# Keys of the second head pair made in the first part of the input projection, and eight weight units of the late stream fetched in the last head pair's period

## The chip, the cores and the metric

The kernel runs on the 8 NeuronCores of one Trainium2 chip, each with TensorE (PE), VectorE (DVE), ScalarE (ACT), GpSimd (POOL), SyncE (SP, which here only issues DMAs) and 16 DMA engines. Every core makes 64 of the 512 rows of the output; the cores exchange nothing. The metric is the device time of the slowest core in microseconds (us). Unless said otherwise, times below are counted from the start of the span of the slowest core, core 5, in one profiled execution.

## What is computed

One layer of a streaming encoder on x of 512 x 2048, float32:

```python
silu_c = silu(c)
mod = silu_c @ w_mod + b_mod            # six vectors of 2048: shift, scale and gate, twice
h = rms_norm(x, g_pre_mix) * (1 + scale_m) + shift_m
p = h @ w_in                            # r, k, v (1024 each), decay 96, iclr 96, gate 256, q_lat 512, kv_lat 256, rope 64
y_rwkv = rwkv7_mixer(p[..., :RWKV_COLS], ...)   # 16 heads of 64: recurrence over 512 tokens
y_mla = mla_mixer(p[..., RWKV_COLS:], ...)      # 8 heads of latent attention, block-causal
o = concat([y_rwkv, y_mla]) @ w_out
x = x + gate_m * rms_norm(o, g_post_mix)
h = rms_norm(x, g_pre_ffn) * (1 + scale_f) + shift_f
x = x + gate_f * rms_norm(conv_ffn(h, ...), g_post_ffn)   # w_up 2048 x 11264, conv of width 3, w_down 5632 x 2048
```

In the mixer each column of p is first mixed with its value at the token before (`mu_shift`); the keys are then scaled by `k_k` and normed per head.

## The kernel before

Features lie on the partitions and tokens along the free axis, 512 to a PSUM bank. Three stages follow each other (`stage_mix`, `stage_attention`, `stage_ffn`); within one, each engine has its own queue written out by hand, and semaphores tie them together. At the end of a stage all engines meet.

**First part of `stage_mix`.** For each of 16 blocks n of 128 features, VectorE sums two rows of `w_mod` (`sum_mod`, L798), ScalarE makes the modulated block of h (`made`), VectorE masks it (L804), and PE's `first_part(n)` multiplies it, in float32, with the block's piece of `w_in` (L1107, L1111). A piece holds the 1280 columns that are needed for the core's own 128 last tokens only (r of all pairs, and the gate's low-rank columns) and 4 x 128 columns needed for all tokens: the two blocks of low-rank columns, k of pair 0 and v of pair 0. Three pieces are in flight, and piece n + 3 waits for `block_used` of block n. The four full-width results stand in banks 7, 0, 1 and 2, the own columns in banks 3 to 6, 320 columns each.

**The keys and values of the later pairs** come from *units* of `w_in`, 512 KB each, four to a head pair (two for the keys, two for the values). For these both h and the weight are split into a rounded part and a remainder: ScalarE rounds the unit (`round_unit`, L605), GpSimd makes the remainder (L581), and PE makes three products per block (`product`, L1134), 24 per unit, 96 per pair of heads. The 96 of pair 1 lie between the first part and pair 0; those of pair p + 2 are spread over the gaps of pair p (`fill`).

**Before pair 0** VectorE, ScalarE and PE work through a chain for it: the mixing with the token before (`shifted`, L783 and L785), the keys' square (L638), the small products (`small`, L1150 to L1155), the tanh and sigmoid steps, the spread of the norms (L1171), and the tiles of pair 0 (L859 to L900).

**Eight pairs** (`pair(p)`), each some 50 us long, hold the recurrence in chunked form. SP loads the `w_mod` rows 32 to 95 meanwhile, three in flight, and in the last two pairs the eight 512 KB units of the query columns (`load_q`). After the last sum of `w_mod` it issues `w_q` (3 MB) and `w_k` (1 MB), which lie over the buffers of the `w_mod` rows.

**The stream.** `w_out`, `w_up` and `w_down` are 148 units of 1 MB in 19 slots: 8 over h (`stream_h`), 3 over the ring of `w_in` units, 8 over the work area. In `stage_attention` SP issues the first 11 units, then others as their places come free; from unit 19 on each waits until PE has used the unit 19 before it (`used`). PE uses the first eight in `project_unit` (L1427, L1430), between the pieces of attention. PE's part of attention begins with the norms' sums (L1529 to L1537) and then needs `w_q` (L1544).

Of the kernel before, what the change touches and what calls it, by code (L numbers as in the profile page):

```python
# [23 lines left out]
P = 128  # L24
D = 2048
T = 512
# [15 lines left out]
PIECE = OWN_COLS + 4 * P  # L42
# [280 lines left out]
UNITS_IN = 4 * KV_STAGES + Q_UNITS  # L323
# [3 lines left out]
def stage_mix(nc, mem, m, d):  # L327
# [12 lines left out]
    with nc.cleanup_on_exit(), ExitStack() as ctx:  # L340
# [76 lines left out]
        OCOLS = OWN_COLS // 4  # L417
# [44 lines left out]
        def stage_unit(f, j):  # L462

            return 4 * (f - 1) + j
# [10 lines left out]
        def _(sp):  # L475
# [88 lines left out]
            for j in (6, 7):  # L564
                load_q(j)

# [30 lines left out]
        def _(act):  # L597
# [37 lines left out]
            def squared_keys(q):  # L635

                act.wait_ge(s["kv"], 2 * q + 1)
# [56 lines left out]
            round_unit(stage_unit(1, 0))  # L694
            act.wait_ge(s["block_used"], KD)
            for n in range(4):
                act.activation(own[:, n * OCOLS:(n + 1) * OCOLS], bank[3 + n][:, 0:OCOLS], ACT.Copy).then_inc(s["own"], 1)
            round_unit(stage_unit(1, 1))
# [7 lines left out]
            round_unit(stage_unit(1, 2))  # L706
# [4 lines left out]
            for f, j in ((1, 3), (2, 0), (2, 1)):  # L711
                round_unit(stage_unit(f, j))
# [63 lines left out]
        def _(dve):  # L776
# [34 lines left out]
            def keys(f):  # L811

                if f:
# [7 lines left out]
                elif f < KV_STAGES:  # L821
                    shifted(k, b_k[:], 8 + f, "kv")
# [121 lines left out]
            values(0)  # L944
# [10 lines left out]
            k_tile(0)  # L955
            b_tile(0)
            r_tile(0)
            own_bonus(0)
            keys(1)
# [100 lines left out]
        def _(pe):  # L1060
# [39 lines left out]
            def first_part(n):  # L1100
# [13 lines left out]
            def product(f, x):  # L1114
# [8 lines left out]
                if f < LAST_STAGE and x % (2 * UNIT_PRODUCTS) == 0:  # L1123
                    pe.wait_ge(s["kv"], 2 * (f - 1) + 1 + x // (2 * UNIT_PRODUCTS))
# [62 lines left out]
            for x in range(6):  # L1187
                product(1, x)
            pe.wait_ge(s["own"], 4)
# [4 lines left out]
            for x in range(6, 24):  # L1194
# [4 lines left out]
            for x in range(24, 36):  # L1199
# [3 lines left out]
            for x in range(36, 44):  # L1203
                product(1, x)
            iclr(0)
            for x in range(44, 56):
                product(1, x)
            spread(0)
            for x in range(56, 72):
                product(1, x)  # L1210
            rk_sum(0)
            for x in range(72, STAGE_PRODUCTS):
# [1000 lines left out]
```

## Time and profile before

| | |
|---|---|
| median of 3 runs | 1136.26 us (1134.61 to 1161.22) |
| profiled execution | 1135.97 us; its slowest core's span 1134.2 us |
| spans of the cores | 1118.0 to 1134.2 us |
| mean granted clock | 0.959 (core 5) to 0.971 |
| PE busy | 1025.1 us, 90% |
| DVE, ACT, POOL busy | 540.9, 306.2, 109.3 us |
| DMA | 310.91 MB, mean 274 GB/s |

Busy time is time within instructions; PE's matmuls are pipelined, so that a busy PE is not one at its peak. The granted clock is the share of TensorE's full clock (2.4 GHz) that it was given. An idle time is put down to what released the engine last. A row "x8" of PE's float32 products stands for four products: each is two instructions.

### The profile page before, as it was taken

The numbers are of one execution on the slowest core, as the hardware profiler recorded it, in microseconds if no ns is written. First come the engines' busy times: TensorE is split into PE (matmuls) and PEld (weight loads), VectorE is DVE, ScalarE is ACT, GpSimd is POOL, SyncE is SP. The second block draws the span as 40 slices with busy tenths as digits, with TensorE's granted clock in tenths as the row PEclk, the third lists the DMA queues.
The fourth block names the chain that finished last, engine by engine and source line by source line (L and its number), as shares of the span: only waits on it lengthen the run. The fifth ranks groups of instructions, "written<-read, shape, count | busy, mean of one in ns | idle before, by whom it ended". The sixth has DMA issues, their size and how long they took to land. (4 is left out here: it accounts for less than half of the span.)

```text
span 1134.2 us, 22107 instructions; the slowest of 8 cores (1118.0 to 1134.2 us)
## 1 busy us (share of the span) xinstructions
PE 1025.1 (90%) x9854; PEld 542.9 (48%) x9854; DVE 540.9 (48%) x875; ACT 306.2 (27%) x596; POOL 109.3 (10%) x53
## 2 busy tenths in 40 slices
PE   4578779999999999899997899979999999999995
PEld 1234336777777776676774474433222222222221
DVE  6666674877878786568688461020111111111002
ACT  3311115434344434243432231111211111111102
POOL 0311102212122120111120000000000000000000
PEclk9889889999999999799999899999999999999998
DMA  9999995347465656445438799998999999999996
GB/s 286 324 323 342 345 342 186 143 178 244 171 212 194 241 184 206 163 166 199 170 135 334 234 339 365 324 354 291 315 342 344 338 340 344 335 341 345 338 341 246
DMA packets 47512, 310.91 MB, mean 274 GB/s; under 512 B 5300, under 2 KB 5300, under 8 KB 15160
## 3 DMA queue, kind: packets, MB, share of 16 engines
q1 hardware_dynamic: 46552, 306.86, 78.5%
q10 hardware_dynamic: 864, 2.62, 0.7%
q8 instruction: 78, 1.28, 0.4%
q14 instruction: 18, 0.15, 0.1%
HBM read 308.41 MB, written 1.05 MB: 273 GB/s over the span
## 5 line engine op out<-in xcount | busy, mean ns | idle before, releaser
L798 DVE CUSTOM_DVE_ANT_0 work<-work,vec 128x2048 f32<-128x2048 f32 x96 | 242.5, 2531 | 43.0 <-DMA work<-in_w_mod 42.9
L1134 PE MATMUL bank<-h_hi,w_parts 128*128 128x512 f32 x512 | 187.9, 431 | 1.8 <-DVE z L785 1.8
L2072 DVE SCALAR_TENSOR_TENSOR ff_conved<-ff_ut,vec,ff_conved 128x64 f32<-128x64 f32 x88 | 24.5, 278 | 302.6 <-ACT ff_conved L2000 302.1
L581 POOL TENSOR_TENSOR w_parts<-w_raw,w_parts 128x1024 fp32r<-128x1024 f32 x32 | 80.8, 2525 | 355.7 <-ACT w_parts L605 355.7
L1134 PEld LDWEIGHTS bank<-h_hi,w_parts 128*128 128x128 f32 x512 | 95.3, 193 | 26.1 <-issue 9.7
L1134 PE MATMUL bank<-h_lo,w_parts 128*128 128x512 f32 x256 | 107.4, 420 | 0.0
L1107 PE MATMUL bank<-piece,work 128*128 128x320 f32 x128 | 50.3, 549 | 38.8 <-DVE work L804 38.8
L1917 PE MATMUL bank<-stream_h,ff_h 128*64 128x512 f32 x328 | 79.3, 604 | 1.7 <-DMA stream_h<-in_w_up 1.6
L1984 ACT ACTIVATE ff_u<-bank 128x512 f32<-128x512 f32 x11 | 6.6, 598 | 246.6 <-PE bank L1923 246.6
L1917 PE MATMUL bank<-work,ff_h 128*64 128x512 f32 x264 | 63.8, 604 | 1.0 <-DMA work<-in_w_up 1.0
L1111 PE MATMUL bank<-work,piece 128*128 128x512 f32 x128 | 60.8, 620 | 0.0
L1107 PEld LDWEIGHTS bank<-piece,work 128*128 128x128 f32 x128 | 28.9, 236 | 62.6 <-DVE work L804 40.3
L1134 PEld LDWEIGHTS bank<-h_lo,w_parts 128*128 128x128 f32 x256 | 49.4, 193 | 11.8 <-issue 3.1
L972 DVE TENSOR_TENSOR z<-bank,con 128x512 f32<-128x512 f32 x40 | 27.7, 692 | 47.9 <-PE bank L1087 47.9
L725 ACT ACTIVATE work<-bank 128x512 f32<-128x512 f32 x40 | 23.9, 599 | 92.3 <-PE bank L1237 72.9
L1917 PEld LDWEIGHTS bank<-stream_h,ff_h 128*64 128x64 f32 x328 | 20.2, 136 | 58.1 <-issue 50.3
L1844 PE MATMUL bank<-work,ff_hid 128*64 128x512 f32 x176 | 41.1, 601 | 4.7 <-DMA work<-in_w_down 3.1
L614 ACT ACTIVATE work<-z,mod,gs 128x512 f32<-128x512 f32 x16 | 13.0, 814 | 115.4 <-DVE gs L928 111.2
L1079 PEld LDWEIGHTS bank<-z 64*64 64x64 f32 x1792 | 32.4, 142 | 24.5 <-issue 15.3
L1923 PE MATMUL bank<-stream_h,ff_h 128*32 128x512 f32 x328 | 43.7, 605 | 0.0
L1079 PE MATMUL bank<-z 64*64 64x64 f32 x1792 | 39.2, 232 | 3.2 <-ACT z L720 3.2
L1111 PEld LDWEIGHTS bank<-work,piece 128*128 128x128 f32 x128 | 26.5, 207 | 28.7 <-issue 27.0
(318 smaller groups left out, 1452.8 us busy)
## 6 DMA issues: line engine op xcount, KB each, us to landing
work<-in_w_mod SPq DMA_DIRECT2D x96, 1024.0 KB, 7.7
stream_h<-in_w_up SPq DMA_DIRECT2D x41, 1024.0 KB, 24.1
work<-in_w_up SPq DMA_DIRECT2D x33, 1024.0 KB, 19.9
work<-in_w_down SPq DMA_DIRECT2D x22, 1024.0 KB, 30.0
w_raw<-in_w_in SPq DMA_DIRECT2D x32, 512.0 KB, 6.3
stream_h<-in_w_down SPq DMA_DIRECT2D x15, 1024.0 KB, 24.9
piece<-in_pieces SPq DMA_DIRECT2D x16, 896.0 KB, 11.8
stream_ring<-in_w_up SPq DMA_DIRECT2D x14, 1024.0 KB, 24.1
```

What stands on the lines that cost most here:

```text
L581: pool.tensor_tensor(m["w_lo"][:, u % 2, :], m["w_raw"][:, u % 2, :], m["w_hi"][:, u % 2, :].bitcast(F32), ALU.subtract).then_inc(s["lo_re ...
L725: act.activation(dst, chunks(b_even), ACT.Copy).then_inc(s["tre"], 1)
L798: dve.tensor_tensor_reduce(buf[:, u % MSLOTS, :], buf[:, u % MSLOTS, :], silu[:], 1.0, vec(m, "b_mod", c), ALU.mult, ALU.add, accum_out=m[ ...
L972: dve.tensor_tensor(crossed(tq), blocks(r_step), on_all(f"m{LEVELS[l]}"), ALU.mult).then_inc(s["t"], 1)
L1079: mm = pe.matmul(out_, lhsT[HALF[h], c, :], rhs[HALF[h], c, :], start=start, stop=start or c >= NCH - 2)
L1107: pe.matmul(bank[3 + j][:, 0:OCOLS], h[:, OWN], w[:, j * OCOLS:(j + 1) * OCOLS], start=n == 0, stop=n == KD - 1)
L1111: mm = pe.matmul(b[:], w[:, at_:at_ + P], h, start=n == 0, stop=n == KD - 1)
L1134: mm = pe.matmul((b_k if j < 2 else b_v)[:], w[:, u % 2, i * P:(i + 1) * P], h[:, k_, :], start=k_ == 0 and n % 3 == 0, stop=k_ == KD - 1 ...
L1844: mm = pe.matmul(bank[c // 2][HALF[c % 2], :], lhs, unit(n)[:, cols(c)], start=first, stop=last)
L1917: pe.matmul(bank[U[g % 2]][HALF[v], :], h2[:, 2 * i + par, HALO:N], unit(n)[:, cols(2 * par + v)], start=i == 0 and par == 0, stop=i == UP ...
L1923: mm = pe.matmul(bank[UH[g % 2]][QUARTER[c], :], h2[:, 2 * i + c // 2, 0:QT], unit(n)[:, cols(c)], start=i == 0, stop=i == UPU - 1)
L2072: dve.scalar_tensor_tensor(out=conved[:, v, j % 4, :], in0=ut[:, v, j % 4, HALO - 1:N - 1], scalar=conv(n, 4 * v + 1), in1=conved[:, v, j ...
```

## The change

1. A fifth block of 128 full-width columns is added to each piece: k of pair 1. Its product goes to bank 6. The own columns now stand in banks 3, 4 and 5 (512, 512 and 256 columns), in three products for four. A piece has 1920 columns instead of 1792.
2. The two `w_in` units with the keys of pair 1 are gone, with their rounding, their remainders and the 48 products on them; the 48 for its values stay, and the steps for pair 0 are placed anew between them.
3. VectorE's order before pair 0: block 26 of the low-rank columns, values of pair 0, block 27, keys of pair 0; and the keys of pair 1 right after `k_tile(0)`.
4. In the last pair's period SP issues the stream's first eight units (over h) before it waits for the last `w_mod` sum, ahead of `w_q` and `w_k`.

```diff
-PIECE = OWN_COLS + 4 * P
+PIECE = OWN_COLS + 5 * P
...
-UNITS_IN = 4 * KV_STAGES + Q_UNITS
+UNITS_IN = 4 * KV_STAGES - 2 + Q_UNITS
...
-        OCOLS = OWN_COLS // 4
+        OCOLS = (slice(0, T), slice(T, 2 * T), slice(2 * T, OWN_COLS))
...
-            return 4 * (f - 1) + j
+
+            return 4 * (f - 1) + j - 2
...
-            for j in range(2):
+            for j in range(2, 4):
                 load_unit(stage_unit(1, j))
             for q in range(2):
                 load_low(q)
-            for j in range(2, 4):
-                load_unit(stage_unit(1, j))
...
+            sp.wait_ge(s["unit_used"], stage_unit(LAST_STAGE, 0))
+            sp.wait_ge(s["h_own"], 1)
+            for n in range(H_SLOTS):
+                load_stream(sp, m, d, n)
+
             sp.wait_ge(s["mod_summed"], MODS)
             sp.dma_start(wq[:], d["w_q"]).then_inc(m["loaded_q"], 16)
             sp.dma_start(wk[:], d["w_k"]).then_inc(m["loaded_k"], 16)
...
-                act.wait_ge(s["kv"], 2 * q + 1)
+                act.wait_ge(s["kv"], 2 * q + 1 if q else 2)
...
-                    shifted(k, b_k[:], 8 + f, "kv")
+                    shifted(k, (b_k, bank[6])[f][:], 8 + f, "kv")
...
+            dve.wait_ge(s["block_used"], KD)
+            shifted(lat2[:], bank[7][:], 26, "lat")
+            values(0)
+            shifted(lat3[:], bank[0][:], 27, "lat")
             keys(0)
-            shifted(lat2[:], bank[7][:], 26, "lat")
-            shifted(lat3[:], bank[0][:], 27, "lat")
             dve.wait_ge(s["gd_turned"], 1)
             for n in range(2):
                 shifted(latg[:, n, :], bank[3][:, n * P:(n + 1) * P], 24 + n, "latg")
-            values(0)
...
             k_tile(0)
+            keys(1)
             b_tile(0)
             r_tile(0)
             own_bonus(0)
-            keys(1)
             values(1)
...
-                for j in range(4):
-                    pe.matmul(bank[3 + j][:, 0:OCOLS], h[:, OWN], w[:, j * OCOLS:(j + 1) * OCOLS], start=n == 0,
+                for j, of in enumerate(OCOLS):
+                    pe.matmul(bank[3 + j][:, 0:of.stop - of.start], h[:, OWN], w[:, of], start=n == 0,
                               stop=n == KD - 1)
-                for j, b in enumerate((b_odd, b_even, b_k, b_v)):
+                for j, b in enumerate((b_odd, b_even, b_k, b_v, bank[6])):
...
-            for x in range(6):
+            for x in range(48, 54):
                 product(1, x)
...
+            pe.wait_ge(s["kv"], 3)
...
-            for n in range(AT_WQ):
+            for n in range(H_SLOTS, AT_WQ):
                 load_stream(sp, m, d, n)
```

SP's queue at the end of the last pair, before. `in_w_mod` are rows of w_mod, `in_w_in` to `q_raw` the query units; what follows the two branches belongs to the attention stage.

```order
L507 DMA work<-in_w_mod 128x2048 [waits mx_mod_summed] x3
L493 DMA q_raw<-in_w_in 128x1024 [waits mx_unit_used] x2
L568 DMA work<-in_w_q 128x6144 [waits mx_mod_summed]
L569 DMA work<-in_w_k 128x2048
L340 UNCONDITIONAL_BRANCH [waits mx_kept]
L1506 UNCONDITIONAL_BRANCH [waits barrier_Pool_Activation_PE_DVE_SP_release]
L1508 DMA z<-in_late 2x512
L1509 DMA work<-in_early 2x528
L1510 DMA work<-in_w_v 128x2048
L1412 DMA stream_h<-in_w_out 128x2048 x8
L1412 DMA stream_ring<-in_w_out 128x2048 x3
```

The same place in the changed kernel:

```order
L508 DMA work<-in_w_mod 128x2048 [waits mx_mod_summed] x3
L494 DMA q_raw<-in_w_in 128x1024 [waits mx_unit_used] x2
L1418 DMA stream_h<-in_w_out 128x2048 [waits mx_h_own,mx_unit_used]
L1418 DMA stream_h<-in_w_out 128x2048 x7
L572 DMA work<-in_w_q 128x6144 [waits mx_mod_summed]
L573 DMA work<-in_w_k 128x2048
L340 UNCONDITIONAL_BRANCH [waits mx_kept]
```

The eight issues of `stream_h` moved from behind `w_v` in the attention stage to a place ahead of `w_q`.

VectorE's queue just before pair 0, before the change: the last tiles of pair 0, and behind them the mixing of the keys and the values of pair 1 (L783, L785).

```order
L859 SCALAR_TENSOR_TENSOR z<-z,vec,bank 128x512
L866 TENSOR_TENSOR z<-z 128x512
L871 SCALAR_TENSOR_TENSOR work<-work,vec,z 128x66
L876 SCALAR_TENSOR_TENSOR z<-z 128x512
L883 SCALAR_TENSOR_TENSOR z<-z 128x512
L890 TENSOR_TENSOR z<-z 128x512
L896 SCALAR_TENSOR_TENSOR z<-z 128x512
L900 TENSOR_TENSOR work<-work 128x66
L904 TENSOR_TENSOR work<-bank,work 128x66
L783 TENSOR_SCALAR z<-bank,omm 128x512
L785 SCALAR_TENSOR_TENSOR z<-bank,vec,z 128x511
```

The same place in the changed kernel, whose lines stand three lines lower:

```order
L862 SCALAR_TENSOR_TENSOR z<-z,vec,bank 128x512
L869 TENSOR_TENSOR z<-z 128x512
L874 SCALAR_TENSOR_TENSOR work<-work,vec,z 128x66
L879 SCALAR_TENSOR_TENSOR z<-z 128x512
L886 SCALAR_TENSOR_TENSOR z<-z 128x512
L893 TENSOR_TENSOR z<-z 128x512
L786 TENSOR_SCALAR z<-bank,omm 128x512
L788 SCALAR_TENSOR_TENSOR z<-bank,vec,z 128x511
L899 SCALAR_TENSOR_TENSOR z<-z 128x512
L903 TENSOR_TENSOR work<-work 128x66
L907 TENSOR_TENSOR work<-bank,work 128x66
```

The keys of pair 1 moved from behind the last tiles of pair 0 to a place between them; PE waits for the tiles of L896 and L900 (L899 and L903) before pair 0.

## Rows read from the trace of the kernel before

**Rows 1.** The page's first two parts: busy time, and traffic in 40 slices.

```profile
PE 1025.1 (90%) x9854; PEld 542.9 (48%) x9854; DVE 540.9 (48%) x875; ACT 306.2 (27%) x596; POOL 109.3 (10%) x53
...
GB/s 286 324 323 342 345 342 186 143 178 244 171 212 194 241 184 206 163 166 199 170 135 334 234 339 365 324 354 291 315 342 344 338 340 344 335 341 345 338 341 246
```

**Rows 2.** Window, first part: us, busy PE, PEld, DVE, ACT, POOL; clock, DMA, GB/s.

```profile
100.00:150.00 50.00, 38.79 (x93) 19.46 (x91) 32.87 (x39) 8.01 (x12) 6.35 (x5) 0.90 1.00 341
```

**Rows 3.** Timeline of VectorE, first part: start, us, operation, idle before.

```profile
157.69 2.35 DVE L798 CUSTOM_DVE_ANT_0 work<-work,vec 128x2048 f32<-128x2048 f32 x1 [2.61 <-DMA work<-in_w_mod]
...
166.29 2.35 DVE L798 CUSTOM_DVE_ANT_0 work<-work,vec 128x2048 f32<-128x2048 f32 x1 [2.57 <-DMA work<-in_w_mod]
```

**Rows 4.** Timeline of PE, end of the first part up to pair 0.

```profile
152.07 4.64 PE L1107 MATMUL bank<-piece,work 128*128 128x320 f32 x8 [3.01 <-DVE work L804]
156.50 4.40 PE L1111 MATMUL bank<-work,piece 128*128 128x512 f32 x8
...
169.31 2.42 PE L1107 MATMUL bank<-piece,work 128*128 128x320 f32 x8 [2.74 <-DVE work L804]
...
177.15 3.60 PE L1111 MATMUL bank<-work,piece 128*128 128x512 f32 x8
...
208.37 0.63 PE L1134 MATMUL bank<-h_hi,w_parts 128*128 128x512 f32 x2
...
209.06 0.63 PE L1134 MATMUL bank<-h_hi,w_parts 128*128 128x512 f32 x2
...
210.09 1.16 PE L1079 MATMUL bank<-z 64*64 64x64 f32 x64
```

**Rows 5.** Timeline of VectorE, the tiles of pair 0.

```profile
200.27 0.75 DVE L859 SCALAR_TENSOR_TENSOR z<-z,vec,bank 128x512 f32<-128x512 f32 x1 [3.09 <-PE bank L1171]
...
205.74 2.89 DVE L896 SCALAR_TENSOR_TENSOR z<-z 128x512 f32<-128x512 f32 x1
```

**Rows 6.** Timelines of ScalarE and GpSimd before pair 0.

```profile
185.00 0.71 ACT L638 ACTIVATE z<-z,vec 128x512 f32<-128x512 f32 x1
...
187.02 0.42 ACT L704 ACTIVATE work<-work 128x256 f32<-128x256 f32 x1
...
193.62 0.23 ACT L642 ACTIVATE work<-bank 128x66 f32<-128x66 f32 x1 [2.49 <-PE bank L1155]
...
196.68 0.69 ACT L656 ACTIVATE z<-bank,half 128x512 f32<-128x512 f32 x1
...
205.37 2.70 POOL L581 TENSOR_TENSOR w_parts<-w_raw,w_parts 128x1024 fp32r<-128x1024 f32 x1 [2.23 <-ACT w_parts L605]
```

**Rows 7.** SP's and PE's timelines, landings of single issues, a window of the change of stage.

```profile
624.25 0.90 SPq L493 DMA_DIRECT2D q_raw<-in_w_in  x2
638.72 0.33 SPq L568 DMA_DIRECT2D work<-in_w_q  x1
...
q_raw<-in_w_in SPq DMA_DIRECT2D x2, 512.0 KB, 10.1
...
work<-in_w_q SPq DMA_DIRECT2D x1, 3072.0 KB, 12.1
...
stream_h<-in_w_out SPq DMA_DIRECT2D x2, 1024.0 KB, 29.9
...
655.00 7.36 PE L1544 MATMUL bank<-z,work 128*128 128x66 f32 x64
...
645.00:650.00 5.00, 2.29 (x9) 2.21 (x10) 0.00 (x0) 2.75 (x4) 0.00 (x0) 0.62 0.93 305
```

**Rows 8.** Groups by line: PE on the first eight units; windows where the queue ran dry.

```profile
L1427 PE MATMUL bank<-stream_h,work 128*64 128x512 f32 x64 | 15.5, 605 | 0.0
...
720.00:725.00 5.00, 5.00 (x43) 3.57 (x39) 0.00 (x0) 0.39 (x1) 0.00 (x0) 1.00 0.76 257
...
770.00:775.00 5.00, 5.00 (x32) 1.09 (x28) 0.48 (x3) 1.55 (x6) 0.00 (x0) 1.00 0.33 51
```

**Rows 9.** The chain that ended last: start, us, what.

```profile
1092.70 30.39 DMA work<-in_w_down
```

More of the change, by code:

```diff
@@ L693, in _ @@
             rounded(KD - 1)
-            round_unit(stage_unit(1, 0))
+            round_unit(stage_unit(1, 2))
             act.wait_ge(s["block_used"], KD)
-            for n in range(4):
-                act.activation(own[:, n * OCOLS:(n + 1) * OCOLS], bank[3 + n][:, 0:OCOLS], ACT.Copy).then_inc(s["own"], 1)
-            round_unit(stage_unit(1, 1))
+            for n, of in enumerate(OCOLS):
+                act.activation(own[:, of], bank[3 + n][:, 0:of.stop - of.start], ACT.Copy).then_inc(s["own"], 1)
+            round_unit(stage_unit(1, 3))
             act.wait_ge(s["lat"], 1)
@@ L710, in _ @@
             exponents(0)
-            for f, j in ((1, 3), (2, 0), (2, 1)):
-                round_unit(stage_unit(f, j))
+            for j in range(2):
+                round_unit(stage_unit(2, j))
             def pair(p):
@@ L1123, in product @@
                 if f < LAST_STAGE and x % (2 * UNIT_PRODUCTS) == 0:
-                    pe.wait_ge(s["kv"], 2 * (f - 1) + 1 + x // (2 * UNIT_PRODUCTS))
+                    pe.wait_ge(s["kv"], 2 * (f - 1) + 1 + x // (2 * UNIT_PRODUCTS) if f > 1 else 1)
                 if f == LAST_STAGE and x == 0:
@@ L1186, in _ @@
             pe.wait_ge(s["h_lo"], KD)
-            for x in range(6):
+            for x in range(48, 54):
                 product(1, x)
-            pe.wait_ge(s["own"], 4)
+            pe.wait_ge(s["own"], 3)
             for n in range(2):
@@ L1193, in _ @@
             mm.then_inc(s["gd_turned"], 1)
-            for x in range(6, 24):
+            for x in range(54, 58):
                 product(1, x)
@@ L1198, in _ @@
             decay(0)
-            for x in range(24, 36):
+            for x in range(58, 64):
                 product(1, x)
@@ L1202, in _ @@
             small(0)
-            for x in range(36, 44):
+            for x in range(64, 70):
                 product(1, x)
             iclr(0)
-            for x in range(44, 56):
+            for x in range(70, 76):
                 product(1, x)
             spread(0)
-            for x in range(56, 72):
+            for x in range(76, 86):
                 product(1, x)
             rk_sum(0)
-            for x in range(72, STAGE_PRODUCTS):
+            for x in range(86, STAGE_PRODUCTS):
                 product(1, x)
+            pe.wait_ge(s["kv"], 3)
             def pair(p):
@@ L2132 @@
     pieces = np.concatenate([w[:, :1024], w[:, lo[2]:lo[3]], w[:, lo[0]:lo[1]], rope_lo, w[:, lo[1]:lo[2]], rope_hi,
-                             w[:, 1024:1024 + P], w[:, 2048:2048 + P]], 1).reshape(KD, P, PIECE)
+                             w[:, 1024:1024 + P], w[:, 2048:2048 + P], w[:, 1024 + P:1024 + 2 * P]], 1).reshape(KD, P, PIECE)
     parts = []
     for p in range(1, NPAIR):
-        parts += [w[:, g * 1024 + p * P:g * 1024 + (p + 1) * P] for g in range(1, 3)]
+        parts += [w[:, g * 1024 + p * P:g * 1024 + (p + 1) * P] for g in range(1 if p > 1 else 2, 3)]
     parts += [w[:, lo[4]:lo[5]]]
```

3 lines of the change are left out of this document (1 added, 2 removed).

## The prediction

> **What bounds the kernel now.** I read the page first, then the windows, and then the timelines of the places that the change touches. The page [rows 1] shows TensorE (PE) busy for 90% of the span, and DMA traffic near 340 GB/s at both ends of the program and half of that in between. The window of the first part [rows 2] has a DMA share of 1.00 at 341 GB/s while PE works 38.8 of 50 us. Four regimes follow.
>
> 1. First part, to 180.75 us. Vector's modulation sums wait for their DMA in every step, and the steps come 8.6 us apart (157.69 to 166.29) [rows 3]. One step moves two modulation rows of 1.05 MB and a piece of 0.92 MB, 3.01 MB, which is 8.8 us at 341 GB/s. It is DMA-bound. A step's eight products take 2.42 + 3.60 us, or 4.64 + 4.40 us where the granted clock was low, and the last two steps run back to back, without an idle time between them [rows 4].
> 2. From there to pair 0, at 210.09 us: PE multiplies with no idle time in its rows [rows 4].
> 3. Pairs and attention: PE is busy all the time, apart from the change of stage.
> 4. The stream at the end. The last long wait in the chain is for a unit's DMA, 30.39 us from 1092.70 [rows 9]; before it PE took up units faster than the queue brought them and lived on the 19 slots in stock. What counts for the end is therefore the last moment at which the slots were full and the queue idle. That moment is 770 to 775 us, DMA share 0.33 at 51 GB/s [rows 8]: SP waits for PE to give back a slot. Then 148 - 34 = 114 units are left, 119.5 MB, 350 us at 341 GB/s, and 773 + 350 = 1123 is where that wait ends (1092.7 + 30.4). So the end is the time at which PE takes up the feed-forward plus a constant.
>
> **The change, first half (keys of pair 1).**
>
> *First part.* Sixteen pieces grow by 65.5 KB: 1.05 MB, +3.1 us at 341 GB/s [rows 2]. PE gets a fifth full-width product per step; four take 3.60 us, so one is 0.9 us [rows 4]. The own columns stay 1280, now in three products, which I leave out. In 14 steps the 0.9 us hides under the DMA (6.9 against 9.0 us); at the low clock it would not quite (8.8 + 1.1 = 9.9 us). The last two steps run back to back after the last sum, so there it shows twice. The first part ends 3.1 + 1.8 = 4.9 us later.
>
> *Up to pair 0.* This takes 29.3 us now (180.75 to 210.09). Of 96 products 48 go. Three take 0.69 us [rows 4], so that is 11.1 us of PE. The two roundings on ScalarE and two remainders on GpSimd that go with them lie beside PE. But the first product now waits for the values, the second of Vector's pairs of operations instead of the first (+1.5 us), so PE alone would be done after 19.7 us. Behind it stands a chain over three engines with little slack: Vector's tile L896 for pair 0 ends at 208.6 [rows 5], 1.5 us before PE is through. I count that chain from the end of the first part. The keys are now the fourth pair of operations, 4 x 1.5 = +6.0 us. From the keys' square to the gate's sigmoid are 2.4 us (185.00 to 187.44) [rows 6], +8.4. Then come the small products, which so far had 36 products ahead of them and now 16; they take 1.5 us, to +9.9, where before they ended at 193.6, +12.9 [rows 6]. From there to the end of the learning rate's tanh are 3.8 us (193.6 to 197.4), +13.7, and the spread of the norms takes 1.1, +14.8. From L859 at 200.27 to the end of L896 are 8.4 us [rows 5], and the keys of pair 1 now stand ahead of L896, 1.5 us: +24.7, about +24.8 with the small L900 behind it. L896 takes 2.89 us where L859 takes 0.75; it began inside a GpSimd remainder (205.37 to 207.8) [rows 5, 6]. With fewer remainders it may escape, -2 us; I take half of that. Pair 0 starts at +23.8 instead of +29.3, which gives -5.5 us. The bounds are -8.5 (two such operations escape) and -3.
>
> *PE then idles some 4 us ahead of pair 0*, which it does not now. After the idle stretch at the change of stage the granted clock was 0.62, between its levels of 1.2 and 2.4 GHz [rows 7]. Pair 0 at the lower level for 10 us would cost 5 us; it costs nothing if the clock holds, as it did after 2.74 us of idle time at 169.31 [rows 4]. I take +1.
>
> The first half is +4.9 - 5.5 + 1 = +0.4 us, bounds -4 and +8.
>
> **The second half (the stream's first eight units).** They were issued at 647.9 us; now SP comes to them right after the last two query units, at 625.2 [rows 7]. *What it gains:* nothing at the end. The queue already runs dry at 720 to 725 us (share 0.76) and again at 770 to 775 [rows 8]; in both places it waits for a slot that PE frees. Nor does PE wait for these units: the 64 products on them have no idle time ahead [rows 8]. Eight units earlier only make the idle stretches longer.
>
> *What it costs* is the order on SP's queue. w_q (3.15 MB) and w_k stand behind the eight units now. w_q was issued at 638.72 into an empty queue and landed 12.1 us later, at 650.8, 4.2 us before L1544 uses it at 655.00 [rows 7]. The queue lands in the order of issue: units issued at 652.6, behind 9 MB, took 29.9 us [rows 7]. The two last query units, issued at 624.25, took 10.1 us, the second to 635.1; behind it are 8.39 MB of units and 3.15 MB of w_q, 33.8 us at 341 GB/s. So w_q lands at 669 and L1544 starts 14 us late. Nothing else on PE's queue can go ahead of it, and behind it PE works almost without idle time to the feed-forward, so the 14 us go through to the end by the constant above. Upper bound 16 us (if a third of it goes at the 305 GB/s of 645 to 650 [rows 7]); lower bound 10 us (at the 365 GB/s of the best slice [rows 1]) and, if the order were not kept, 0. w_k is issued behind w_q. If the queue were full at about 10 MB, the most that waits in it at one time now, SP would be held there until some 643 us, before the stage ends at 645, so I cost that at nothing; with a smaller limit each us behind 645 would count in full. After 14 us without work PE restarts at a lower clock. L1544's 64 products take 7.36 us at the full one [rows 7]; I add 1.5 us, bounds 0 and 5.
>
> The page "DMA: Bandwidth & Descriptors" of the Trainium skill, section "Queues, rings and completion order", speaks against this step: "completion is **not FIFO per issuing engine**". By it w_q could complete ahead of units issued before it, and the sum would lose its 14 us. The landings of this trace are in the order of issue.
>
> **Sum:** +0.4 + 14 + 1.5 = +16 us. The profiled execution took 1135.97 us for a span of 1134.2, and the median of the runs is 1136.26, so the one stands for the other. 1136 + 16 = 1152 us.
>
> **Rivals.**
>
> *A. w_q is in time after all; not slower.* One mechanism: the 16 DMA engines serve w_q beside the units and not behind them. It decides once w_q lands before 655. Only the first half stays: 1136.0 + 0.4, by its bounds 1132 to 1144 us. For it: w_q has no dependence on the units, and 16 engines work independently. Against it: the 29.9 us above. Chance 0.17; the rule cited above is this rival.
>
> *B. The head start pays.* Between 635 and 638.7 and again around the change of stage the queue is short of work, about 8 us in all by the slices at 135 and 234 GB/s [rows 1]. Filled, it would give 1128 us if the stream alone set the end. Against it stand the idle stretches at 720 and 770. Chance 0.06.
>
> *C. The first part becomes PE-bound.* If the granted clock stays low, steps of 9.9 us instead of 9.0 cost up to 16 x 0.9 = 14 us more, and SP, which waits for a step's end before it loads the piece three steps on, fetches late: 1158 to 1168 us. Against it: PE has more work between its waits now, and still idles 2 us a step. Chance 0.13.
>
> **Numbers.** The forecast (1140 to 1158 us) has 0.64. The predicted time is 1152 us; the range 1134 to 1163 takes in most of A and the lower half of C. 2% is 22.7 us, about what a measurement of this kernel can tell from no change. Faster by more (under 1113.5): 0.01. Slower by more (over 1159): 0.12, from C. Within: 0.87.
>
> **What would show it.** In the changed profile: steps of the first part 9.0 us apart, its last product at about 185.7; pair 0 at about 209.5, after idle time; the eight units issued at 625, w_q landing some 30 us after its issue; L1544 with 13 or 14 us of idle time ahead, put down to the DMA of w_q; the queue idle for longer than before at 720 to 790. Less than 5 us ahead of L1544 makes the second half wrong. Pair 0 before 206 us or after 215 makes the first half wrong. PE waiting for the stream before 1050 makes the constant wrong.

## The result, and the profile after

| | before | after |
|---|---|---|
| median | 1135.43 us (4 runs) | 1160.8 us (1159.44 to 1162.61, 4 runs) |
| ratio, 95% interval | | 1.0231 (1.0206 to 1.0256) |
| span of the slowest core, profiled | 1134.2 us (core 5) | 1158.6 us (core 6) |
| spans of the cores | 1118.0 to 1134.2 us | 1146.5 to 1158.6 us |

The change makes the kernel 2.3% slower, some 25 us. The forecast was 1152 us (+16) with a range to 1163, and its likeliest case was "within 2%". The direction and the main mechanism came out, the size did not. Some executions of any of these kernels, one of the four before (1161.22 us) among them, are some per cent longer with the cores of one die at a lower clock; the ratios here and below are of the others alone, so that they can differ a little from the quotient of two medians.

The page of the changed kernel, to be read beside [rows 1]:

```profile
span 1158.6 us, 22002 instructions; the slowest of 8 cores (1146.5 to 1158.6 us)
PE 1033.8 (89%) x9806; PEld 535.8 (46%) x9806; DVE 541.5 (47%) x875; ACT 303.7 (26%) x593; POOL 106.1 (9%) x51
PEclk9898999899999999999989579988999999999999
DMA  9999996246565756656479965798999999999995
GB/s 273 332 320 339 344 338 215 80 172 243 180 203 197 243 187 208 221 179 236 143 250 329 344 229 176 241 333 276 311 341 344 331 341 345 332 342 344 335 343 195
```

PE has 48 instructions fewer, and is busy for 8.7 us longer. Time at a lower clock does that: the slice from 637 to 666 us (the 23rd; a slice is 29 us) has clock 5, the next 7. In the three slices from 666 to 753 us the queue moves 229, 176 and 241 GB/s, where the kernel before had 339, 365 and 324: the early units have filled the slots, and SP waits.

To tell where the time went I cut the span at fixed instructions of PE and took each stretch's median over the eight cores, so that no single core's clock decides:

| stretch | before | after | forecast of the difference | measured |
|---|---|---|---|---|
| first part | 136.50 | 142.40 | +4.9 | +5.9 |
| its end to pair 0 | 29.90 | 26.05 | -5.5 | -3.85 |
| pair 0 to the first query product | 371.50 | 373.10 | +1 | +1.6 |
| last pair, to the attention stage | 50.30 | 51.80 | 0 | +1.5 |
| attention stage, to the first product of w_q | 7.55 | 20.95 | +14 | +13.4 |
| the 64 products of w_q | 7.10 | 13.50 | +1.5, with the next row | +6.4 |
| from there to the first unit | 16.70 | 18.65 | | +1.95 |
| to the transposes of h in the feed-forward | 84.70 | 85.75 | 0 | +1.05 |
| to the end | 373.65 | 376.70 | 0 | +3.05 |

The cores' median span grows by 30 us, the slowest core's by 24.4: before, one core (5) spent 17 us more than the others in the pairs and stood alone at the end. Three stretches carry most of the loss: the wait for w_q, the products on it, and the way from there to the first unit, 21.8 us together.

The counterpart of [rows 7] on core 6: SP's timeline, the landings of single issues (KB, us; the unit is the last of the eight), and PE's timeline.

```profile
614.79 4.87 SPq L1418 DMA_DIRECT2D stream_h<-in_w_out  x8
629.26 0.33 SPq L572 DMA_DIRECT2D work<-in_w_q  x1
629.63 0.60 SPq L573 DMA_DIRECT2D work<-in_w_k  x1
...
stream_h<-in_w_out SPq DMA_DIRECT2D x1, 1024.0 KB, 32.3
...
work<-in_w_q SPq DMA_DIRECT2D x1, 3072.0 KB, 31.7
work<-in_w_k SPq DMA_DIRECT2D x1, 1024.0 KB, 34.3
...
649.07 1.07 PE L1543 MATMUL bank<-z,con 64*64 64x512 f32 x2
661.01 13.92 PE L1550 MATMUL bank<-z,work 128*128 128x66 f32 x64 [10.86 <-DMA work<-in_w_q]
674.72 2.07 PE L1555 MATMUL bank<-z,con 128*128 128x264 f32 x4
676.72 5.15 PE L1561 MATMUL bank<-z,work 128*64 128x66 f32 x64
```

The last of the eight units is issued at 619.08 and lands at 651.38. w_q is issued at 629.26 and lands 31.7 us later, at 660.96; its first product starts at 661.01. PE stood still for 10.86 us ahead of it. Then the 64 products take 13.92 us for 7.36. The clock says why; windows of the same core (columns as in [rows 2]):

```profile
650.00:655.00 5.00, 0.14 (x1) 0.00 (x0) 4.96 (x5) 0.07 (x1) 0.00 (x0) 0.70 1.05 374
655.00:660.00 5.00, 0.00 (x0) 0.00 (x0) 1.20 (x2) 0.00 (x0) 0.00 (x0) 0.50 0.93 331
660.00:665.00 5.00, 3.99 (x19) 4.00 (x19) 0.00 (x0) 0.00 (x0) 0.00 (x0) 0.50 1.00 339
665.00:670.00 5.00, 5.00 (x25) 5.00 (x25) 0.00 (x0) 0.39 (x1) 0.00 (x0) 0.50 1.00 346
670.00:675.00 5.00, 5.00 (x25) 5.00 (x25) 0.00 (x0) 0.04 (x1) 0.00 (x0) 0.50 0.75 295
...
710.00:715.00 5.00, 5.00 (x34) 2.55 (x34) 1.50 (x4) 0.78 (x2) 0.00 (x0) 1.00 0.18 26
```

The granted clock is 0.50, the 1.2 GHz level, for all 64 products, though PE was busy all through 665 to 675. It falls from 0.70 to 0.50 in the stretch in which PE does nothing. The last row is the idle queue: a DMA share of 0.18, 26 GB/s, where the kernel before moved 324 on average (709 to 737 us) [rows 1]. The queue stays short of work up to 740 us (shares of 0.32 to 0.61), and is so once more from 785 to 790 (0.24).

The chain that ended last, against [rows 9]:

```profile
1115.66 31.78 DMA work<-in_w_down
```

That wait ends at 1147.4, and before at 1123.1: 24.3 us later, as the whole span.

### The profile page after: what moved, and what is told of

Its sections match the earlier page's. It is cut to its first block and busy times, and to the rows that moved or that the text cites. A ratio compares the mean times of both kernels' runs of the same rounds, so it can differ in the third digit from the quotient of the medians.

```text
span 1158.6 us, 22002 instructions; the slowest of 8 cores (1146.5 to 1158.6 us)
## 1 busy us (share of the span) xinstructions
PE 1033.8 (89%) x9806; PEld 535.8 (46%) x9806; DVE 541.5 (47%) x875; ACT 303.7 (26%) x593; POOL 106.1 (9%) x51
## 3 DMA queue, kind: packets, MB, share of 16 engines
HBM read 308.41 MB, written 1.05 MB: 267 GB/s over the span
## 5 line engine op out<-in xcount | busy, mean ns | idle before, releaser
L1138 PE MATMUL bank<-h_hi,w_parts 128*128 128x512 f32 x480 | 173.0, 424 | 3.3 <-DVE work L788 3.3
L585 POOL TENSOR_TENSOR w_parts<-w_raw,w_parts 128x1024 fp32r<-128x1024 f32 x30 | 76.0, 2533 | 345.4 <-ACT w_parts L609 345.4
L1138 PE MATMUL bank<-h_lo,w_parts 128*128 128x512 f32 x240 | 99.8, 416 | 0.0
L1138 PEld LDWEIGHTS bank<-h_hi,w_parts 128*128 128x128 f32 x480 | 87.3, 189 | 26.5 <-issue 12.0
L1111 PE MATMUL bank<-piece,work 128*128 128x512 f32 (+1 forms) x96 | 48.9, 656 | 34.3 <-DVE work L807 34.3
L1115 PE MATMUL bank<-work,piece 128*128 128x512 f32 x160 | 73.2, 605 | 0.0
L1111 PEld LDWEIGHTS bank<-piece,work 128*128 128x128 f32 x96 | 20.9, 231 | 67.8 <-DVE work L807 35.7
L1138 PEld LDWEIGHTS bank<-h_lo,w_parts 128*128 128x128 f32 x240 | 45.4, 189 | 11.4 <-issue 3.8
L1115 PEld LDWEIGHTS bank<-work,piece 128*128 128x128 f32 x160 | 31.6, 197 | 33.0 <-issue 31.8
```

Of the source, the lines that this page charges most:

```text
L585: pool.tensor_tensor(m["w_lo"][:, u % 2, :], m["w_raw"][:, u % 2, :], m["w_hi"][:, u % 2, :].bitcast(F32), ALU.subtract).then_inc(s["lo_re ...
L1111: pe.matmul(bank[3 + j][:, 0:of.stop - of.start], h[:, OWN], w[:, of], start=n == 0, stop=n == KD - 1)
L1115: mm = pe.matmul(b[:], w[:, at_:at_ + P], h, start=n == 0, stop=n == KD - 1)
L1138: mm = pe.matmul((b_k if j < 2 else b_v)[:], w[:, u % 2, i * P:(i + 1) * P], h[:, k_, :], start=k_ == 0 and n % 3 == 0, stop=k_ == KD - 1 ...
```

## The experiments

Each was compared with the kernel before on the same chip. Medians are over the runs given; stretches are the medians over the cores, as above.

### One half at a time

**e1_stream_only** is the kernel before with the eight units moved, **e2_keys_only** the changed kernel with them moved back.

```diff
 e1, on the kernel before:
+            sp.wait_ge(s["unit_used"], stage_unit(LAST_STAGE, 0))
+            sp.wait_ge(s["h_own"], 1)
+            for n in range(H_SLOTS):
+                load_stream(sp, m, d, n)
             sp.wait_ge(s["mod_summed"], MODS)
 ...
-            for n in range(AT_WQ):
+            for n in range(H_SLOTS, AT_WQ):
```

> The kernel before with only the early stream. Theory (the second half costs by the order on SP's queue, and by the low clock after the wait): w_q lands some 31 us after its issue, L1550's counterpart idles 11 to 14 us and runs at the low clock (13.5 us for 64 products instead of 7.1); median over the cores +22 us of the +30 that the whole change shows there, 1154 to 1160 us for the slowest core. Rival 1 (the first half is what costs): under +8 us. Rival 2 (both halves are needed, their effects add through contention in the last pair): 1140 to 1150.

> The changed kernel with the eight units issued where they were. Theory: only the first half is left, the first part ends 5 to 6 us later, the way to pair 0 is 4 us shorter, w_q is in time: 1136 to 1140 us. Rival 1 (the first half costs the rest too, by a lower clock in the pairs): over 1145. Rival 2 (the first half is a gain that the second hides): under 1132.

e1: 1160.44 us (1154.14 to 1167.70, 4 runs) against 1137.79; ratio 1.0188 (1.0117 to 1.0259), +21 us. The wait for w_q is there in full (20.90 to its first product), so are the products (13.50) and the way to the first unit (18.50); everything ahead is as before.

e2: 1143.12 us (10 runs); ratio 1.003 (0.9981 to 1.008), +3 us, and no effect lies inside the interval. Its first part takes 142.40 us, the way to pair 0 26.75, and the attention stage's three stretches are back at 7.15, 7.10 and 16.70.

So the second half of the change costs about 21 of the 25 us, and the first half at most 9 and likely 3. Within these intervals the two add up.

### What the wait costs, apart from its length

**e5_busy_wait** gives PE work while it waits: 14 full-width products on constants, into a bank that nobody reads, ahead of the wait for w_q.

```diff
+            for n in range(14):
+                pe.matmul(bank[5][:], con(m, "ident"), con(m, "reset", T), start=True, stop=True)
             pe.wait_ge(m["loaded_q"], 16)
```

> The changed kernel with 14 float32 products of 512 columns (results unused) ahead of PE's wait for w_q, some 12 us of work within the wait of 11 to 14 us. Theory (of the +30 us over the cores, about 8 are the low clock after the wait): L1550's 64 products take 7.1 us again instead of 13.5 and what follows up to the first project unit loses its 2 us too; 1152 to 1154 us against 1161. Rival (the products are slow because of contention, not the clock): 13 us for the 64 products and the same time or more.

1157.76 us (4 runs), ratio 1.0172 (1.0091 to 1.0253), some 7 us under the change's ratio, though the intervals overlap; the stretches tell it better. PE's timeline of core 5:

```profile
647.15 1.07 PE L1543 MATMUL bank<-z,con 64*64 64x512 f32 x2
648.14 12.29 PE L1546 MATMUL bank<-con 128*128 128x512 f32 x28
660.27 7.25 PE L1552 MATMUL bank<-z,work 128*128 128x66 f32 x64
667.36 1.11 PE L1557 MATMUL bank<-z,con 128*128 128x264 f32 x4
```

The wait is as long as before the edit (20.10 us to the first product of w_q), but the 64 products take 7.05 and the way on 16.70. The low clock behind the wait is thus worth 13.50 - 7.05 + 18.65 - 16.70 = 8.4 us. The forecast had 1.5, and 5 as its upper bound. On three cores (3, 6, 7) the products still took over 13 us. There PE had idled between the unused products and w_q, for 2.59, 2.11 and 2.17 us, and the granted clock, 1.00 through the unused products, was 0.50 again. Core 6 is the slowest, so that the median of the runs probably understates the cure.

### The same units behind w_q

**e3_wq_first** leaves the eight units in the last pair's period, but issues w_q and w_k ahead of them. **e7_four_early** and **e6_four_behind** do both orders with four units, on the kernel before.

```diff
 e3, on the changed kernel:
+            sp.wait_ge(s["mod_summed"], MODS)
+            sp.dma_start(wq[:], d["w_q"]).then_inc(m["loaded_q"], 16)
+            sp.dma_start(wk[:], d["w_k"]).then_inc(m["loaded_k"], 16)
             sp.wait_ge(s["unit_used"], stage_unit(LAST_STAGE, 0))
 ...
-            sp.wait_ge(s["mod_summed"], MODS)
-            sp.dma_start(wq[:], d["w_q"]).then_inc(m["loaded_q"], 16)
-            sp.dma_start(wk[:], d["w_k"]).then_inc(m["loaded_k"], 16)
 ...
 e6, on the kernel before:
             sp.dma_start(wk[:], d["w_k"]).then_inc(m["loaded_k"], 16)
+            for n in range(4):
+                load_stream(sp, m, d, n)
 ...
-            for n in range(AT_WQ):
+            for n in range(4, AT_WQ):
```

e7 has the four units where e1 has its eight.

> The changed kernel with w_q and w_k issued ahead of the eight units, all still in the last pair's period. Theory (order is the cost, and the head start gains nothing because PE frees the slots later anyway): the same as the first half alone, 1136 to 1140 us, no idle time ahead of w_q's products, and the queue idle for longer at 720 to 790 us. Rival (the head start pays once w_q is out of its way): 5 to 8 us below the first half alone. Rival (the units contend with w_q and code loading however they are ordered): 5 us or more above it.

> The kernel before with four units issued ahead of w_q. Theory (the wait is the bytes ahead of w_q): with 4.2 MB less in front, w_q lands 12 us earlier than in the run with eight, 19 to 20 us after its issue, the wait ahead of its products shrinks from 11 to 14 us to about 1 to 2, and the clock stays high, so that the 64 products take 7.1 to 9 us: 1136 to 1142 us. Rival (a fixed delay from mixing in one queue): the wait stays above 6 us.

> The kernel before with only four units issued early, and these behind w_q and w_k. The run with eight behind w_q and w_k cost 8 us over the first half alone: SP was held at the eighth issue until the stage could not end, and the small mask loads behind the units came late. Theory (whatever stands behind the units pays, the head start itself gains nothing): with four units neither happens, every stretch between marks is as before within 1 us, and the time is the same, 1133 to 1139 us. Rival (the head start pays once nothing stands behind it): 4 us or more faster, and the queue less idle at 720 to 790 us.

**e3**: 1154.65 us (4 runs), ratio 1.0137 (1.0053 to 1.0222), +16 us where I had expected the loss to go. The wait for w_q is gone (7.20, 7.10), but two others have come. The last pair takes 56.25 us to the attention stage for 52.15 in e2, and the way from w_q's products to the first unit 21.50 for 16.70. SP's and PE's timelines of core 5; the second row is the last of the eight issues by itself:

```profile
636.67 10.68 SPq L1418 DMA_DIRECT2D stream_h<-in_w_out  x8
...
641.62 5.72 SPq L1418 DMA_DIRECT2D stream_h<-in_w_out  x1
...
650.22 1.98 PE L1535 MATMUL bank<-z,con 128*128 128x66 f32 x8 [9.01 <-ACT z L1641]
...
678.66 3.01 PE L1594 MATMUL bank<-z,work 128*128 128x512 f32 x4 [3.21 <-DMA work<-in_early]
```

In the changed kernel the eight issues took 4.87 us; behind w_q and w_k they take 10.68, of which the last one 5.72, and the stage cannot end until SP has come through. At that last issue w_q, w_k and seven units of 1 MB were on the queue, 11.5 MB of which nothing had landed in full; it seems that the queue takes no more then, and the issue holds SP. The third row is what follows: PE idles for 9.01 us at the change of stage (5.3 to 9.5 over the cores, 3.4 in e2). The fourth: the attention stage's first small load, a mask, now stands behind the units and comes 3.21 us late, and the four products behind it take 3.01 us for 1.98. These two stretches are 8.9 us. Between the ratios of e3 and e2 lie 12 us; the 3 that are left are less than the intervals resolve.

**e7**, measured with e6, e8 and e9 against 1149.23 us: 1157.01 us (10 runs), ratio 1.0065 (1.0013 to 1.0118). Half the units make w_q land 18.7 us after its issue, and the wait is short, but the clock does not stay high as I had expected. PE's timeline and windows of core 0:

```profile
646.16 1.07 PE L1542 MATMUL bank<-z,con 64*64 64x512 f32 x2
648.16 12.93 PE L1549 MATMUL bank<-z,work 128*128 128x66 f32 x64 [0.93 <-DMA work<-in_w_q]
...
645.00:650.00 5.00, 4.07 (x19) 2.64 (x18) 4.13 (x4) 1.28 (x3) 0.00 (x0) 0.84 0.88 315
650.00:655.00 5.00, 5.00 (x26) 5.00 (x25) 3.29 (x5) 0.39 (x1) 0.00 (x0) 0.50 0.99 354
655.00:660.00 5.00, 5.00 (x25) 5.00 (x25) 0.00 (x0) 0.00 (x0) 0.00 (x0) 0.50 1.02 352
660.00:665.00 5.00, 5.00 (x29) 4.12 (x29) 1.49 (x1) 1.36 (x3) 0.00 (x0) 0.50 0.97 323
```

Here a wait of 0.93 us was enough: the clock goes to 0.50 and the products take 12.93 us. Six other cores waited for 2.7 to 4.0 us, and their products took 12.4 to 13.9. Core 2 waited as long as core 0, and there the clock stayed at 1.00:

```profile
658.40 7.36 PE L1549 MATMUL bank<-z,work 128*128 128x66 f32 x64 [0.90 <-DMA work<-in_w_q]
```

No run tests what decides between the two. Over the cores the wait adds some 3 us (10.20 for 7.55 before and 7.15 in e6) and the clock behind it 7.3 (12.50 for 7.10, and 18.60 for 16.70). Where the clock falls, its price hardly depends on the length of the wait.

**e6**: 1155.21 us (12 runs), ratio 1.001 (0.9938 to 1.0083). Last pair 50.30, attention 7.15, 7.10, 16.70: none of the costs of e3 or e7, and no gain either. Four units fetched earlier without a cost bring nothing that was measured; the interval leaves at most 7 us, and no run has all eight without a cost.

### Where the first half's time goes

**e10_no_fifth** is e2 with the wide pieces loaded but the fifth product made for the first block only; **e11_narrow** is e2 with pieces of 1792 columns, and its fifth product takes the fourth's columns once more. In both the keys of pair 1 are thus not the right ones. **e12_late_remainder** is e2 with one of GpSimd's remainders held back until VectorE's chain for pair 0 is through.

```diff
 e10:
+                    if j == 4 and n:
+                        continue
-                    mm = pe.matmul(b[:], w[:, at_:at_ + P], h, start=n == 0, stop=n == KD - 1)
+                    mm = pe.matmul(b[:], w[:, at_:at_ + P], h, start=n == 0, stop=n == KD - 1 or j == 4)
 e11:
-PIECE = OWN_COLS + 5 * P
+PIECE = OWN_COLS + 4 * P
 ...
-                    at_ = OWN_COLS + j * P
+                    at_ = OWN_COLS + min(j, 3) * P
 e12:
                 pool.wait_ge(s["hi_ready"], u + 1)
+                if u == 2:
+                    pool.wait_ge(s["bc"], 1)
```

> The first half alone with the wide pieces loaded but the fifth product made for the first block only, so that the keys of pair 1 are incomplete. It measures the DMA's part of the 5.9 us by which the first part grew. Theory (3.1 us of DMA, 1.8 us of PE at the end, and the rest by SP waiting for late steps): first part +3 us against before, 139.5 from first to last product over the cores. Rival (the added PE work is the whole cost): below 138. Rival (the DMA is the whole cost): 142 as with all five.

> The first half alone with pieces of the old width, the fifth product made on the fourth's columns, so that the keys of pair 1 are wrong. It measures PE's part of the first part's growth. Theory: +2 to 3 us against before, 138.5 to 139.5, and the sum of both parts is the 5.9 us. Rival (the steps became PE-bound): 141 to 143.

> The first half alone, with GpSimd's remainder of the first unit of stage 2 held until the last tile of pair 0 is made. Theory (VectorE's operations of two on-chip inputs stand still during a GpSimd remainder): L886 takes 0.69 us instead of 2.88 and L899 0.69, and the way from the first part to pair 0 is 2 to 3.5 us shorter than the 26.7 us, 23 to 24.7; what pair 0 then waits for the unit may cost it again. Rival (the long operations are not GpSimd's doing): 26.5 to 27.

Each ran once (1133.92, 1132.58 and 1134.40 us, against 1135.42) and is read for its stretches. The first part takes 139.80 us in e10 (the DMA's share alone) and 139.55 in e11 (PE's alone), against 136.50 in the profile of before: +3.3 and +3.05, near the two terms of the forecast, 3.1 and 1.8. But the six kernels of this study whose first part is that of the kernel before have 137.5 to 141.1 us there (e13, of the same comparison, 138.1), so this stretch moves by itself by more than either term. The kernels with both (the change, e2, e3, e5) have 142.4 to 142.9, and e12 144.25; their mean is 3.9 us above the mean of the seven unchanged ones (142.9 for 139.1).

Two pieces of the stretch tell the terms apart better. From the start of VectorE's last modulation step to PE's last product, the shortest time over the cores is 13.86 or 13.87 us in every kernel with four full-width products at its end, e10 too, and 15.57 in every kernel with five, e11 too. So PE's part is 1.7 us. Ahead of that, the steps are 9.34 us apart in e10 (median over the cores of the mean step), 9.19 in e11 and 9.16 in e13, which has neither. So the DMA's part is some 0.2 us a step, 15 x 0.18 = 2.7 us. The second is less firm: over all kernels the steps are 9.11 to 9.30 us without the wider pieces and 9.29 to 9.43 with them.

e12's way to pair 0 takes 24.10 us for e2's 26.75. VectorE's timelines of core 6, first of the changed kernel and then of e12; L886 and L899 of the one are L883 and L896 of the other:

```profile
206.12 0.69 DVE L879 SCALAR_TENSOR_TENSOR z<-z 128x512 f32<-128x512 f32 x1
206.72 2.88 DVE L886 SCALAR_TENSOR_TENSOR z<-z 128x512 f32<-128x512 f32 x1
...
211.76 1.72 DVE L899 SCALAR_TENSOR_TENSOR z<-z 128x512 f32<-128x512 f32 x1
```

```profile
208.60 0.68 DVE L883 SCALAR_TENSOR_TENSOR z<-z 128x512 f32<-128x512 f32 x1
...
211.45 0.68 DVE L896 SCALAR_TENSOR_TENSOR z<-z 128x512 f32<-128x512 f32 x1
```

GpSimd's remainders in the changed kernel, on the same core:

```profile
206.51 2.54 POOL L585 TENSOR_TENSOR w_parts<-w_raw,w_parts 128x1024 fp32r<-128x1024 f32 x1 [12.45 <-ACT w_parts L609]
210.59 2.35 POOL L585 TENSOR_TENSOR w_parts<-w_raw,w_parts 128x1024 fp32r<-128x1024 f32 x1 [1.54 <-ACT w_parts L609]
```

L886 begins at 206.72, just inside the remainder of 206.51, and takes 2.88 us for 0.68; L899 begins at 211.76, inside the remainder of 210.59, and takes 1.72. With the remainder held back both take 0.68, and nothing is given back in the pairs (370.25 us to the first query product).

### The clock ahead of the feed-forward, and in the kernel before

The kernel before loses its clock at two places of its own. **e8_loads_first** holds the second feed-forward unit until ScalarE's five small loads have landed; **e9_warm** is e8 with four unused products in PE's idle time ahead of the second norm; **e13_warm_before** is the kernel before with those four, and one more at each side of the change of stage.

```diff
 e8:
             for n in (*range(AT_REST, SLOTS), *range(SLOTS + NPAIR, UNITS)):
+                if n == AT_REST + 1:
+                    sp.wait_ge(s["loads"], 16 * 5)
 e9, and e13:
             over_tokens("", 2, True)
+            for n in range(4):
+                pe.matmul(bank[4][:], con(m, "ident"), con(m, "reset", T), start=True, stop=True)
             pe.wait_ge(s["root"], 1)
 e13, at the end of the last pair and at the start of attention:
+            pe.matmul(bank[5][:], con(m, "ident"), con(m, "reset", T), start=True, stop=True)
```

> The kernel before; SP holds its second unit of the feed-forward stage until the five loads on ScalarE's queue have landed. The queue has 5 us of idle time at 770 to 775 with all slots full, so the units can wait. Theory (the end is PE's resumption plus a constant): x_halo lands some 10 us earlier, VectorE's wait for it (1.3 us behind PE's last product) ends, and the stretch from the first project unit to the transposes of h is 1 to 2 us shorter, 1134 to 1137. Rival (the stream's continuity sets the end): the time rises by the 5 to 9 us for which the units wait.

> The last run's kernel with four float32 products of 512 columns (results unused) on PE in its 4 us gap ahead of the second norm. Theory (the low clock after a gap costs as the half-speed products show): the 16 transposes of h take 2.2 us instead of 3.8 and the first products of the feed-forward run at full clock, so PE resumes 2 to 4 us earlier and the end comes as much earlier, 1130 to 1134 us. Rival (the clock falls whatever stands in the gap, or the products delay the norm): same or up to 3 us slower than the last run.

> The kernel before, with unused float32 products of 512 columns in PE's gaps: four ahead of the feed-forward's second norm, one at the end of the mixer stage and one at the start of attention. Theory (the price of a gap is the low clock behind it): the transposes of h take 2.05 us instead of 3.8 and the first feed-forward products run at full clock, PE resumes 4 us earlier, attention's first sums take 2 us less; 4 to 6 us faster than before. Rival (the tail is bound by the DMA from earlier on, or the slowest core's clock decides): within 2 us of before.

**e8**: 1150.92 us (10 runs), ratio 1.0027 (0.9973 to 1.0082). The last of the loads lands after 14.3 us instead of 26.7, and the stretch up to the transposes of h stays 84.70 us: it wasn't the limit.

**e9**: 1147.40 us (11 runs), ratio 0.9964 (0.991 to 1.0019). PE's timeline, of the kernel before (core 5) and then of e9 (core 3):

```profile
763.03 0.60 PE L1871 MATMUL bank<-ff_stat,con 128*64 128x1 f32 x8 [4.23 <-ACT ff_hid L1967]
...
765.15 3.78 PE L1887 MATMUL bank<-ff_diag,ff_x 128*128 128x128 f32 x16 [1.01 <-DVE ff_diag_halo L2044]
```

```profile
749.71 3.68 PE L1884 MATMUL bank<-con 128*128 128x512 f32 x8
753.43 0.41 PE L1873 MATMUL bank<-ff_stat,con 128*64 128x1 f32 x8
...
755.16 2.05 PE L1891 MATMUL bank<-ff_diag,ff_x 128*128 128x128 f32 x16 [1.02 <-DVE ff_diag_halo L2048]
```

With PE busy in the gap of 4.23 us the transposes take 2.05 us for 3.78. That is the whole local effect, under 2 us.

**e13**: 1131.73 us (12 runs) against 1135.42; ratio 0.9987 (0.9946 to 1.0027). From the attention stage's start to w_q it takes 4.75 us for 7.55; from h to the end 372.0 for 373.65, inside the spread of that stretch. That is less than the 4 to 6 us that I had expected, and a gain of this size is too small for the interval to confirm; no version of this study beats the kernel before by more than its measurement is uncertain.

## Why the prediction was right, and where it was off

- **The direction and the bound: right.** The wait for w_q's DMA takes the place of a load that was in time, nothing covers it, and the end moves with it: the chain's last wait ends 24.3 us later, the span 24.4. e1 has it alone.
- **The wait for w_q, +14: measured +13.4.** The reason given was the order of landing. Every unit issued ahead of w_q landed ahead of it, the last at 651.38 and w_q at 660.96, 31.7 us after its issue; with half the units it was 18.7 us, with none 12.1. These times follow the bytes ahead, so rival A falls for loads of this size. The Trainium skill's "DMA: Bandwidth & Descriptors", section "Queues, rings and completion order", says that completion is not FIFO per issuing engine. One small load agrees with it: in e3 the 4 KB of in_early, issued at 649.94, released PE at 678.66, and the last unit, issued 8 us before it, landed at 679.81. No large load here overtook another. On the slowest core the row says 10.86 us of idle time where I had forecast 13 or 14 as its sign; there PE was ready 20.9 us after w_q's issue (629.26 to 650.14), where before it was 16.3 (638.72 to 655.00), and the landing took 31.7 us for the forecast's 30.
- **The low clock behind the wait, +1.5 with bounds 0 and 5: the step that failed.** It is 8.4 us (6.45 on the 64 products and 1.95 behind them, e5). I sized it as a few us of restart, from a window of clock 0.62 [rows 7]. But that window already showed a clock that had fallen at the change of stage, and a second pause comes some 7 us behind that; e7 shows that even 0.93 us there can be enough, and e5's core 6 that 2.11 us behind 12 us of work can be, too. The right bound stood in [rows 7] too: 64 products of 7.36 us at half the clock are 14.7 us, so that the upper bound should have been 7.4 for them alone. This term is 7 of the 9 us by which the forecast time was short. Over the cores' median the kernel lost 30 us, so the sum was short by 14 there; the other half is small terms, each inside or near the spread of its stretch. The forecast gave "over 1159" a chance of 0.12, and that from rival C; it came, but by the low clock.
- **The head start is worth 0: right, as far as the runs tell.** e6 has four earlier units without their cost and gains nothing, and the queue of the changed kernel idles at 26 GB/s from 710 to 715. Had the stream alone set the end, the last stretch would have become shorter as PE came later; it is 376.70 us in the changed kernel, 375.3 in e1 and 374.2 in e3, for 373.65 before. Nor does PE wait for the stream before 1050: on core 6 its first such wait ends at 1066.1. The constant held. The place was not 720 to 790 but 666 to 753, since the slots filled up earlier. Rival B falls.
- **The first part, +4.9: +5.9 against the profile of before.** Rival C, steps of 9.9 us, didn't come: VectorE's last two steps lie 9.45 us apart (162.23 to 171.68), and the mean step is 9.35 us for 9.11 before. The 8.6 us of [rows 3] were the last step alone, so the base was read too low, while the growth that I forecast, 0.2 us a step, came. PE's term, 1.8, measured 1.7. The +5.9 is the larger because the profile of before has the shortest first part of the seven unchanged kernels (136.5 to 141.1 us); against their mean it is about 4.

```profile
162.23 2.35 DVE L801 CUSTOM_DVE_ANT_0 work<-work,vec 128x2048 f32<-128x2048 f32 x1 [3.22 <-DMA work<-in_w_mod]
...
171.68 2.35 DVE L801 CUSTOM_DVE_ANT_0 work<-work,vec 128x2048 f32<-128x2048 f32 x1 [3.42 <-DMA work<-in_w_mod]
```

- **Up to pair 0, -5.5: -3.85.** The chain was the right one: PE idles 4.41 us ahead of pair 0, for VectorE. What failed is "may escape, -2 us; I take half": VectorE's operation did not escape GpSimd's remainder but met it one line earlier (2.88 us), and the last one met the next (1.72). e12 takes the remainder away and has 24.10 us, -5.8.

```profile
213.77 1.99 PE L1083 MATMUL bank<-z 64*64 64x64 f32 x64 [4.41 <-DVE work L903]
```

- **Low clock ahead of pair 0, +1:** the 64 small products take 1.99 us for 1.16 [rows 4], so the clock did fall behind the idle time. Pair 0 to the queries is +1.6, in a stretch that varies from 370.1 to 373.7 between kernels that are alike there.
- **"I cost that at nothing", SP held by a full queue:** true of the change itself, where w_k's issue took 0.60 us. It is not a small matter, though: in e3 the same units behind w_q hold SP for 10.68 us, and the stage with it.
- **The last stretch, +3.05 with 0 forecast.** Kernels alike there have 372.0 to 381.3 us, so no effect is to be read from it; the constant from the feed-forward to the end is good to a few us, no better. Part of the spread is the clock. In some profiles two or four cores of a die were granted a clock of 0.81 for some 100 us of it. Cores 0 to 3 of e6 were, and have 383.5 to 386.0 us, its cores 4 to 7 were not, and have 375.3 to 378.4. The windows of its cores 0 and 5:

```profile
780.00:860.00 80.00, 78.79 (x370) 19.40 (x364) 7.48 (x34) 11.39 (x28) 0.00 (x0) 0.81 0.90 306
```

```profile
780.00:860.00 80.00, 80.00 (x444) 21.27 (x440) 8.82 (x40) 11.21 (x28) 0.00 (x0) 1.00 0.97 329
```

Neither the profile of before nor that of the changed kernel has such a stretch.

Open: what else makes the first and the last stretch vary, what sets the 0.81, and why 0.93 us of idle time lowered the clock on one core of e7 and 0.90 us on another did not.

## What to carry to other kernels

A prefetch on a shared queue isn't free because its data is early: ask what is issued behind it, when that is needed, and how many bytes then stand ahead of it. Price a new wait of TensorE as its length plus the products behind it at half the clock until the full one is seen again. Here the second was some 7 us with waits of 0.93 to 4 us and 8 with one of 11; once, behind 0.90 us, it was nothing. Before fetching a stream earlier, look for the last moment at which its slots are full and its queue idle: if there is one, the head start should be worth nothing, as it was here.

## What the runs showed of the hardware

- Behind a pause of 0.93 us the granted clock was 0.50 while PE worked without a pause for 13 us (e7, core 0); behind one of 0.90 us on core 2 it was 1.00. With unused products in the pause it stays at full speed (e5: 7.25 us for 13.92), but where 2.11 us of the pause were left open it fell all the same (13.6 us).
- An issue can hold SP when much is outstanding: eight of 1 MB took 4.87 us with some 3 MB ahead of them (two modulation rows and two query units that had still to land), and 10.68 with the 4.2 MB of w_q and w_k ahead, of which the last one 5.72.
- Beside 1.00 and 0.50, a granted clock of 0.81 stood for some 100 us at a time on two or four cores of a die (e6, cores 0 to 3).
- An operation of VectorE with two tensors from SBUF takes 2.88 us for 0.68 when it begins within one of GpSimd's, and waits out its rest. The Trainium skill's "SBUF — State Buffer", section "SBUF: two separate sides", has an exclusive lock between such a pair of operations, and the rows agree: with GpSimd held back it takes 0.68 (e12).
